# A routed expert layer on one Trainium2 core: 112 instead of 96 tokens fetched row by row, 400 columns in the dense products, one rounding moved to ScalarE

## The chip, the cores and the metric

The program runs on one core of one Trainium2 chip. The metric is the device time of one execution in microseconds, from the first to the last instruction; less is better. A run has five engines that work side by side, each through its own list of instructions in order: TensorE (PE: matrix products, with PEld for its weight loads), VectorE (DVE), ScalarE (ACT), GpSimd (POOL) and SyncE (SP, which here only issues transfers). They wait for each other by semaphores. Transfers between the main memory and the core's own memory run on 16 shared DMA engines.

## The reference

The whole program is two transformer blocks; the change lies in one layer of the first, a mixture of 16384 experts. For every token it scores two sets of 128 keys per head, takes the 16 best pairs in each of 8 heads, and so chooses 128 experts per token, each with a weight g:

```python
sv, si = lax.top_k(s, K)                                   # K = 16, two halves
cand = sv[:, :, 0, :, None] + sv[:, :, 1, None, :]
cidx = si[:, :, 0, :, None] * N_KEYS + si[:, :, 1, None, :]
top_s, sel = lax.top_k(cand.reshape(C, PEER_HEADS, K * K), K)
eidx = jnp.take_along_axis(cidx.reshape(C, PEER_HEADS, K * K), sel, axis=-1)
g = jax.nn.softmax(top_s, axis=-1)
u = u_tab[eidx]
act = jax.nn.gelu(jnp.einsum('chkd,cd->chk', u, xb).astype(jnp.float32), approximate=False)
w = (g * act).astype(xb.dtype)
return jnp.einsum('chk,chkd->cd', w, v_tab[eidx])
```

There are 512 tokens of width 1024. Both tables (u and v) have 16384 rows of 1024 numbers, 64 MB each.

## The kernel before

All of it is in one function, `peer`. The kernel treats most tokens densely: it computes the activation of all 16384 experts for each of `DTOK` tokens, multiplies it with a matrix that holds g where an expert was chosen and zero elsewhere, and multiplies that with all of v. The last `STEPS` of the 512 tokens are treated by number instead: GpSimd fetches their 128 chosen rows of u, and later of v and VectorE does the arithmetic. One fetch is an indirect DMA of 128 rows x 4 KB, one row for each partition; it is called a step here, and there are as many steps as fetched tokens. `STEPS` is 96, `DTOK` 416.

**The two dense passes.** The table u is gone through in 128 chunks of 128 experts (the U pass), then v in 128 chunks (the V pass). A chunk is a tile of 128 x 1024 weights. Every tile goes through a ring of three slots that the whole program shares (class `Feed`): SP loads it (`load_to`, into `w`) once the tile three before it is split; ACT rounds it (`round_to`, L271, `w_hi`) once it has landed and PE is done with the tile three before; another engine, here DVE, makes the rest (`split_to`, L281, `w_lo`); then PE takes it. PE works at full precision by three products for each 128 x 128 block (L316 to L318: high x high, low part of the data, low part of the weights), 24 matmuls a chunk of `DTOK` columns each.

**U pass.** After a chunk, ACT takes the gelu of the result into `Ao` (three slots; it waits until the one three before is stored) and SP stores it to main memory. Between its chunks PE also computes the key scores and builds the matrix of weights g, in blocks of 8 tokens (`gate_block`, 16 short matmuls each); DVE runs the top-k search for 128 tokens at a time (four routes, the loop over `ROUTE`), prepares the blocks (`hots`), and does all splits of the pass. Its order is written out by hand: `weights()` stands for "split the next tile", `early()` for "one step of the fetched tokens" (`first`: wait for the fetched rows, multiply with the token's row and sum). `early()` begins with the second route, once SP has spread the token rows and expert numbers over the partitions (12 transfers, issued in a row at chunk 19), and there are `EARLY` = 68 of them; the other 28 steps of u come in the V pass. POOL issues the fetches, four rows ahead at most.

**V pass.** For chunk n DVE's loop does in this order: `weighed` (gate x activation into `Wf`, L1937), one step of a fetched token (`first` or, from chunk 32 on, `second_of`), the split of tile n (L281), the rounding of the product to `Ws.hi` (L410) and its rest `Ws.lo` (L413). ACT only rounds tiles. PE waits for the rest of chunk n and the split of tile n. SP's loop has this order, and each of its waits holds all that stands behind it:

```python
for n in range(AS, NK):
    load_act(n)              # waits: chunk n - 3 weighed
    if n == AS + 1:
        load_gates(1)
    if n % QUAD == QUAD - 2 and 2 <= n // QUAD + 1 < NK // QUAD:
        load_gates(n // QUAD + 1)
    lin.ring.load_to(sp, V0 + n)   # tile n - 1; waits: tile n - 4 split
```

So tile m is issued behind the activations of chunk m+1, which wait until chunk m-2 is weighed; and once in eight chunks the gate matrices of eight chunks (1664 KB) are issued just ahead of a tile, on the same queue.

Of the kernel before, what the change touches and what calls it, by code (L numbers as in the profile page):

```python
# [35 lines left out]
F32 = mybir.dt.float32  # L36
# [8 lines left out]
P = 128  # L45
D = 1024
# [1194 lines left out]
DUP = 4  # L1241
GROUPS = ((64, 448), (32, 416))
STEPS = sum(n for n, first in GROUPS)
# [3 lines left out]
Q_WEIGHTS = 15  # L1247
EARLY = 68


def peer(kit, io):
# [4 lines left out]
    with Stage(kit, "peer") as st:  # L1256
# [35 lines left out]
        AS = 3  # L1292
        A = at("act_in", 46080, [P, AS, SEQ])

# [8 lines left out]
        share = at("shares", small + 4 * STEPS, [P, STEPS])  # L1303
        assert small + 8 * STEPS <= 46080 and 2 * DTOK * QUAD * 4 <= 26624
        group_of = [g for g in groups for _ in range(g["n"])]
# [19 lines left out]
        groups[0]["row"] = nc.alloc_sbuf_tensor_at("peer_row_here0", [P, D], F32, offset=io["mixT_at"] + 12288)  # L1325
        for g, x in enumerate(groups[1:]):
            x["row"] = st.sb(f"row_here{g + 1}", [P, D])
        total = nc.alloc_sbuf_tensor_at("peer_fn_total", [P, SEQ], F32, offset=io["mixT_at"] + 12288)
# [98 lines left out]
        with nc.Block() as block:  # L1427

            @block.sync
            def _(sp):  # L1430
# [19 lines left out]
                for c in range(NK + 1):  # L1450
                    lin.ring.load_to(sp, U0 + c + 6)
                    if c:
                        n = c - 1
                        sp.wait_ge(gelued, n + 1)
                        sp.dma_start(a_dram[n * P:(n + 1) * P, :], Ao[:, n % AS, 0:DTOK]).then_inc(a_stored[n % AS], 16)
                    if c == TURN + 3:
                        sp.wait_ge(experts_known, 2)
                        sp.wait_ge(rows_copied, 1)
                        for x in groups:
                            n, t0 = x["n"], x["first"] - (SEQ - P)  # L1460
                            for e in range(x["rep"]):
                                sp.dma_start(x["mine"][e * n:(e + 1) * n, :, :],
                                             chosen[t0:t0 + n, :, e * n:(e + 1) * n]).then_inc(spread, 16)
                                sp.dma_start(x["row"][e * n:(e + 1) * n, :], rows[t0:t0 + n, :]).then_inc(spread, 16)
                    if c == NK - 8:
                        for i in range(2):
                            sp.wait_ge(g_stored[i], 16 * len(range(i, n_slices, 2)))
                        load_gates(0)
                    if c == NK - 6:
                        for n in range(AS):  # L1470
                            sp.wait_ge(a_stored[n], 16)
                            load_act(n)
# [139 lines left out]
            def _(act):  # L1612
# [39 lines left out]
                for c in range(NK):  # L1652
# [17 lines left out]
                    act.activation(Ao[:, c % AS, 0:DTOK], ps[:, c % 2, 0:DTOK], ACT.Gelu).then_inc(gelued, 1)  # L1670
                lin.ring.round_to(act, V0 + SHARES)
                act.wait_ge(dotted, 1)
                act.activation(dots[:, :], dots[:, :], ACT.Gelu).then_inc(dots_gelued, 1)
                lin.ring.round_to(act, V0 + NK + 2)

            @block.vector
            def _(dve):
# [76 lines left out]
                def first(s):  # L1754

                    x = group_of[s]
                    dve.wait_ge(fetched[s % ROWS], 16 * (s // ROWS + 1))
                    own.step(dve.scalar_tensor_tensor(out=G[:, s % ROWS, :], in0=G[:, s % ROWS, :], scalar=1.0, in1=x["row"][:, :],
                                                      op0=ALU.mult, op1=ALU.mult, accum_out=dots[:, s:s + 1]))
                    own.wait()  # L1760
                    dve.nop().then_inc(row_used, 1)  # L1761
# [11 lines left out]
                for r, j in enumerate(ROUTE):  # L1773
# [22 lines left out]
                    for i in range(NS):  # L1796
                        own.step(dve.max_index(si[:, i, 8:16], svf[:, i, 8:16], rest[:, i, :]))
                        if i == 7:
                            weights()
                    own.wait()  # L1800
                    weights()
# [19 lines left out]
                    weights()  # L1821
                    if r:
                        early()
                    for h in range(PH):
# [42 lines left out]
                    own.link(dve.tensor_tensor(three[:, 0:2, :], eq[:, :, 0, :], eq[:, :, 1, :], ALU.add))  # L1867
                    weights()
                    dve.wait_ge(exped, r + 1)
                    own.link(dve.tensor_reduce(tot[:, :], tops[:, :, :], AX, ALU.add))  # L1870
# [23 lines left out]
                    for b in of_route[r]:  # L1894
                        weights()
                        hots(b)
                        if r:
                            early()
                dve.wait_ge(turned, ST)
                for x in groups:  # L1900
# [29 lines left out]
                for n in range(NK):  # L1930
# [26 lines left out]
                    lin.ring.split_to(dve, V0 + n + 1)  # L1957
                    dve.wait_ge(weighed, n + 1)
                    Ws.write_hi(dve, (slice(None), n % WS, slice(0, DTOK)), x).then_inc(w_hi, 1)
                    dve.wait_ge(w_hi, n + 1)  # L1960
# [1117 lines left out]
```

## Time and profile before

| | |
|---|---|
| three timed runs | 2901.66, 2902.96, 2904.36 us (median 2902.96) |
| profiled execution, first to last instruction | 2903.1 us |
| U pass in it (first to last matmul of the 128 chunks) | 347.0 to 996.5, 649.5 us |
| V pass in it | 997.5 to 1581.6, 584.1 us |
| busy share of the span: PE, DVE, ACT, POOL | 96%, 62%, 35%, 35% |

The profiled execution agrees with the timed runs, so its times can be set against them without a correction. A busy share is an average over stages: what the change is worth has to be read in the two passes. Matmuls are pipelined and their records overlap; the spacing of their starts, or busy time divided by their count in a stretch without a stall, tells how fast PE goes.

### The profile page before, as it was taken

The page shows a single profiled execution, that of the slowest core. Times are in us where ns is not written, and L with a number is a line of the kernel's source. Part 1 is how long each engine was busy: PE and PEld are TensorE (multiplying, and loading weights), DVE is VectorE, ACT ScalarE, POOL GpSimd, SP SyncE. Part 2 cuts the span into 40 slices and gives each one's busy share as a digit, 9 for nine tenths or more (in the row PEclk, how much of TensorE's full clock was granted, in tenths as well). Part 3 has the DMA queues.
Part 4 walks back from the last instruction along what each step waited for, and adds up shares of the span by engine and source line. Part 5 has one row for each costly group of instructions (what it writes and reads, how often), then busy time and mean ns, then how long its engine had stood idle before and what let it go on. Part 6 is the DMA issues. An engine that isn't in the chain of part 4 may idle for free. (4 is left out here: it accounts for less than half of the span.)

```text
span 2903.1 us, 37964 instructions
## 1 busy us (share of the span) xinstructions
PE 2784.6 (96%) x14284; PEld 2453.4 (85%) x14284; DVE 1806.9 (62%) x3383; ACT 1004.8 (35%) x1573; POOL 1006.4 (35%) x645
## 2 busy tenths in 40 slices
PE   8898999999999999999999999999999798999998
PEld 7645799999999999999998787888878677788886
DVE  5766688889888587888887653332043888242301
ACT  4355233444444222222223323222133677322222
POOL 3413300212113232333332644444433344444442
PEclk9998999999999999999999999999999899999999
DMA  3102258887969998999995232333333100233332
GB/s 128 44 1 73 80 147 250 267 256 231 299 198 345 321 336 308 321 326 322 325 322 190 88 102 79 96 102 98 95 122 102 32 1 11 77 97 93 100 100 69
DMA packets 195638, 475.71 MB, mean 164 GB/s; under 512 B 17280, under 2 KB 103936, under 8 KB 193152
## 3 DMA queue, kind: packets, MB, share of 16 engines
q1 hardware_dynamic: 114000, 343.24, 36.5%
q0 software_dynamic: 27648, 100.68, 9.9%
q10 hardware_dynamic: 53808, 29.36, 3.3%
q8 instruction: 114, 1.87, 0.3%
q14 instruction: 68, 0.56, 0.1%
HBM read 415.45 MB, written 56.62 MB: 163 GB/s over the span
## 5 line engine op out<-in xcount | busy, mean ns | idle before, releaser
L271 ACT ACTIVATE w_hi<-w 128x1024 fp32r<-128x1024 f32 (+2 forms) x485 | 506.3, 1045 | 1247.8 <-DVE ffn_gates L2176 324.4
L281 POOL TENSOR_TENSOR w_lo<-w,w_hi 128x1024 fp32r<-128x1024 f32 (+2 forms) x229 | 538.8, 2363 | 719.3 <-ACT w_hi L271 719.3
L281 DVE TENSOR_TENSOR w_lo<-w,w_hi 128x1024 fp32r<-128x1024 f32 x256 | 313.5, 1225 | 149.2 <-ACT w_hi L271 120.5
L316 PE MATMUL peer_psum<-xn_hi,w_hi 128*128 128x416 f32 x1024 | 364.9, 356 | 0.0
L316 PE MATMUL peer_psum<-peer_w_hi,w_hi 128*128 128x416 f32 x1024 | 359.3, 351 | 3.9 <-DVE peer_w_lo L413 3.1
L1491 POOL DMA_INDIRECT peer_gathered<-in_peer_u,peer_chosen_here x96 | 147.3, 1534 | 615.7 <-DVEq L1761 488.4
L317 PE MATMUL peer_psum<-xn_lo,w_hi 128*128 128x416 f32 x1024 | 360.1, 352 | 0.0
L318 PE MATMUL peer_psum<-xn_hi,w_lo 128*128 128x416 f32 x1024 | 359.9, 351 | 0.0
L317 PE MATMUL peer_psum<-peer_w_lo,w_hi 128*128 128x416 f32 x1024 | 358.4, 350 | 0.0
L318 PE MATMUL peer_psum<-peer_w_hi,w_lo 128*128 128x416 f32 x1024 | 358.3, 350 | 0.0
L316 PE MATMUL ffn_psum<-ffn_hn_hi,w_hi 128*128 128x512 f32 x704 | 275.7, 392 | 9.4 <-DVE ffn_hn_lo L633 5.6
L318 PE MATMUL ffn_psum<-ffn_hn_hi,w_lo 128*128 128x512 f32 x704 | 275.3, 391 | 0.0
L317 PE MATMUL ffn_psum<-ffn_hn_lo,w_hi 128*128 128x512 f32 x704 | 275.2, 391 | 0.0
L1491 POOL DMA_INDIRECT peer_gathered<-in_peer_v,peer_chosen_here x96 | 161.6, 1684 | 289.4 <-DVEq L1920 276.0
L316 PEld LDWEIGHTS peer_psum<-peer_w_hi,w_hi 128*128 128x128 f32 x1024 | 192.6, 188 | 6.4 <-issue 4.5
L316 PEld LDWEIGHTS peer_psum<-xn_hi,w_hi 128*128 128x128 f32 x1024 | 193.2, 189 | 1.9 <-issue 0.2
L317 PEld LDWEIGHTS peer_psum<-xn_lo,w_hi 128*128 128x128 f32 x1024 | 193.3, 189 | 1.0
L318 PEld LDWEIGHTS peer_psum<-xn_hi,w_lo 128*128 128x128 f32 x1024 | 192.9, 188 | 1.1
L317 PEld LDWEIGHTS peer_psum<-peer_w_lo,w_hi 128*128 128x128 f32 x1024 | 192.5, 188 | 0.7
L318 PEld LDWEIGHTS peer_psum<-peer_w_hi,w_lo 128*128 128x128 f32 x1024 | 192.6, 188 | 0.6
L1670 ACT ACTIVATE peer_act_out<-peer_psum 128x416 f32<-128x416 f32 x128 | 66.3, 518 | 354.4 <-PE peer_psum L318 303.6
L316 PEld LDWEIGHTS ffn_psum<-ffn_hn_hi,w_hi 128*128 128x128 f32 x704 | 133.0, 189 | 40.4 <-issue 6.4
(430 smaller groups left out, 5357.0 us busy)
## 6 DMA issues: line engine op xcount, KB each, us to landing
w<-in_peer_uT SPq DMA_DIRECT2D x128, 512.0 KB, 4.3
w<-in_peer_v SPq DMA_DIRECT2D x128, 512.0 KB, 5.5
w<-in_f_w_gu SPq DMA_DIRECT2D x88, 512.0 KB, 3.7
peer_act<-peer_act_out SPq DMA_DIRECT2D x128, 208.0 KB, 5.3
peer_gate<-peer_gates_out ACTq DMA_DIRECT2D x26, 1024.0 KB, 8.8
peer_gates<-peer_gate SPq DMA_DIRECT2D x16, 1664.0 KB, 9.5
peer_act_in<-peer_act SPq DMA_DIRECT2D x128, 208.0 KB, 4.6
w<-in_f_w_down SPq DMA_DIRECT2D x32, 512.0 KB, 3.5
```

The lines of the kernel that those rows point to most:

```text
L271: act.activation(self.hi[:, x, 0:c], self.buf[:, x, 0:c], ACT.Copy).then_inc(self.rounded, 1)
L281: eng.tensor_tensor(self.lo[:, x, 0:c], self.buf[:, x, 0:c], self.hi[:, x, 0:c].bitcast(F32), ALU.subtract).then_inc(self.split, 1)
L316: pe.matmul(out, w[0], x[0], start=start, stop=False)
L317: pe.matmul(out, w[0], x[1], start=False, stop=False)
L318: return pe.matmul(out, w[1], x[0], start=False, stop=stop)
L1491: pool.indirect_dma_start(G[:, s % ROWS, :], None, table, bass.IndirectOffsetOnAxis(here[:, 0, at0:at0 + 1], 0))\
L1670: act.activation(Ao[:, c % AS, 0:DTOK], ps[:, c % 2, 0:DTOK], ACT.Gelu).then_inc(gelued, 1)
```

## The change

A third group of 16 tokens (columns 400 to 415) joins the two groups of fetched tokens, so 112 tokens are fetched and the dense products have 400 columns. In the new group a step fetches 8 experts for each of 16 tokens, where the groups of 64 and 32 tokens fetch 2 and 4 a token. Its token rows lie in a gap of another tensor, so the product reads them by a view of 16 x 64. `EARLY` goes from 68 to 102, and the `early()` calls that this needs are added in the routes. In the V pass the rounding of the weighed activations moves from DVE to ACT.

```diff
-GROUPS = ((64, 448), (32, 416))
+GROUPS = ((64, 448), (32, 416), (16, 400))
 STEPS = sum(n for n, first in GROUPS)
 DTOK = SEQ - STEPS
-EARLY = 68
+EARLY = 102
...
                             for e in range(x["rep"]):
                                 sp.dma_start(x["mine"][e * n:(e + 1) * n, :, :],
                                              chosen[t0:t0 + n, :, e * n:(e + 1) * n]).then_inc(spread, 16)
-                                sp.dma_start(x["row"][e * n:(e + 1) * n, :], rows[t0:t0 + n, :]).then_inc(spread, 16)
+                                sp.dma_start(x["row"][e * n:(e + 1) * n, :, :],
+                                             rows[t0:t0 + n, :].rearrange("p (a b) -> p a b", a=2 * DT)).then_inc(spread, 16)
...
-                lin.ring.round_to(act, V0 + SHARES)
-                act.wait_ge(dotted, 1)
-                act.activation(dots[:, :], dots[:, :], ACT.Gelu).then_inc(dots_gelued, 1)
+
+                def high(n):
+                    act.wait_ge(weighed, n + 1)
+                    if n >= WS:
+                        lin.ring.done_by(act, V0 + n - WS + 1)
+                    act.activation(Ws.hi[:, n % WS, 0:DTOK], Wf[:, n % 2, 0:DTOK], ACT.Copy).then_inc(w_hi, 1)
+
+                for n in range(NK):
+                    lin.ring.round_to(act, V0 + n + 2)
+                    if n == SHARES - 1:
+                        act.wait_ge(dotted, 1)
+                        act.activation(dots[:, :], dots[:, :], ACT.Gelu).then_inc(dots_gelued, 1)
+                    high(n)
                 lin.ring.round_to(act, V0 + NK + 2)
...
+                    y = G[:, s % ROWS, :].rearrange("p (a b) -> p a b", a=2 * DT)
-                    own.step(dve.scalar_tensor_tensor(out=G[:, s % ROWS, :], in0=G[:, s % ROWS, :], scalar=1.0, in1=x["row"][:, :],
+                    own.step(dve.scalar_tensor_tensor(out=y, in0=y, scalar=1.0, in1=x["row"],
...
                         if i == 7:
                             weights()
+                            if r:
+                                early()
...
                     if r:
+                        early()
                         early()
...
                     weights()
+                    if r:
+                        early()
                     dve.wait_ge(exped, r + 1)
...
                         if r:
                             early()
+                            if b % 2:
+                                early()
...
-                    dve.wait_ge(weighed, n + 1)
-                    Ws.write_hi(dve, (slice(None), n % WS, slice(0, DTOK)), x).then_inc(w_hi, 1)
                     dve.wait_ge(w_hi, n + 1)
                     Ws.write_lo(dve, (slice(None), n % WS, slice(0, DTOK)), x).then_inc(w_lo, 1)
```

Where the order of instructions changes:

**ScalarE, in the V pass.** In front of the change its list there holds nothing but roundings of tiles (`w_hi<-w`); `w_in0` to `w_in2` are the arrivals of the tile in each slot, `w_done` is PE's progress.

```order
L271 ACTIVATE w_hi<-w 128x1024 [waits w_done,w_in0]
L271 ACTIVATE w_hi<-w 128x1024 [waits w_done,w_in1]
L271 ACTIVATE w_hi<-w 128x1024 [waits w_done,w_in2]
L271 ACTIVATE w_hi<-w 128x1024 [waits w_done,w_in0]
L271 ACTIVATE w_hi<-w 128x1024 [waits w_done,w_in1]
```

And now:

```order
L1681 ACTIVATE peer_w_hi<-peer_w 128x400 [waits w_done,peer_weighed]
L271 ACTIVATE w_hi<-w 128x1024 [waits w_done,w_in2]
L1681 ACTIVATE peer_w_hi<-peer_w 128x400 [waits w_done,peer_weighed]
L271 ACTIVATE w_hi<-w 128x1024 [waits w_done,w_in0]
L1681 ACTIVATE peer_w_hi<-peer_w 128x400 [waits w_done,peer_weighed]
L271 ACTIVATE w_hi<-w 128x1024 [waits w_done,w_in1]
```

The rounding of the weighed activations of chunk n (L1681) stands behind the rounding of tile n+1, which stands behind that tile's arrival.

**VectorE, in the V pass.** One turn of its loop and the beginning of the next, before:

```order
L1937 SCALAR_TENSOR_TENSOR peer_w<-peer_gates,peer_act_in 128x416 [waits peer_w_split,peer_gates_in0,peer_act_in1]
L1916 SCALAR_TENSOR_TENSOR peer_gather_sum_2385<-peer_gathered,peer_shares,peer_gather_sum_2385 128x1024 [waits peer_vector_steps,peer_expert_rows_in1]
L281 TENSOR_TENSOR w_lo<-w,w_hi 128x1024 [waits peer_vector_steps,w_rounded,w_done]
L410 CAST peer_w_hi<-peer_w 128x416 [waits peer_weighed]
L413 TENSOR_TENSOR peer_w_lo<-peer_w,peer_w_hi 128x416 [waits peer_w_rounded]
```

And now:

```order
L1960 SCALAR_TENSOR_TENSOR peer_w<-peer_gates,peer_act_in 128x400 [waits peer_w_split,peer_gates_in0,peer_act_in0]
L1939 SCALAR_TENSOR_TENSOR peer_gather_sum_2387<-peer_gathered,peer_shares,peer_gather_sum_2387 128x1024 [waits peer_vector_steps,peer_expert_rows_in2]
L281 TENSOR_TENSOR w_lo<-w,w_hi 128x1024 [waits peer_vector_steps,w_rounded,w_done]
L413 TENSOR_TENSOR peer_w_lo<-peer_w,peer_w_hi 128x400 [waits peer_w_rounded]
L1960 SCALAR_TENSOR_TENSOR peer_w<-peer_gates,peer_act_in 128x400 [waits peer_w_split,peer_gates_in0,peer_act_in1]
```

The cast is gone; the rest (`peer_w_lo`) now waits for ScalarE (`peer_w_rounded`), and the next chunk's `peer_w` stands behind it.

**VectorE, in the gate blocks of a route of the U pass.** A block before is a split, the three kinds of `hots` and one step:

```order
L281 TENSOR_TENSOR w_lo<-w,w_hi 128x1024
L1740 TENSOR_TENSOR peer_first_hot<-peer_iota,idx 128x1024
L1741 TENSOR_TENSOR peer_second_hot<-peer_iota,idx 128x1024
L1745 TENSOR_TENSOR peer_first_hot<-peer_first_hot,gate 128x1024 x2
L1758 SCALAR_TENSOR_TENSOR peer_gathered,peer_dots<-peer_gathered,peer_row_here_2392 128x1024
```

And now, two blocks:

```order
L281 TENSOR_TENSOR w_lo<-w,w_hi 128x1024
L1755 TENSOR_TENSOR peer_first_hot<-peer_iota,idx 128x1024
L1756 TENSOR_TENSOR peer_second_hot<-peer_iota,idx 128x1024
L1760 TENSOR_TENSOR peer_first_hot<-peer_first_hot,gate 128x1024 x2
L1774 SCALAR_TENSOR_TENSOR peer_gathered,peer_dots<-peer_gathered,peer_row_here_2395 128x1024 x2
L281 TENSOR_TENSOR w_lo<-w,w_hi 128x1024
L1755 TENSOR_TENSOR peer_first_hot<-peer_iota,idx 128x1024
L1756 TENSOR_TENSOR peer_second_hot<-peer_iota,idx 128x1024
L1760 TENSOR_TENSOR peer_first_hot<-peer_first_hot,gate 128x1024 x2
L1774 SCALAR_TENSOR_TENSOR peer_gathered,peer_dots<-peer_gathered,peer_row_here_2395 128x1024
```

Every second block has a second step. Each of the three routes that have steps (r = 1, 2, 3) now has 29 where it had 18: 8 more in its 16 blocks and 3 more in its search. On SyncE the spreading of the token rows at chunk 19 goes from 12 transfers to 28, in one row as before.

## Rows read from the trace of the kernel before

**Rows 1.** The page: the span of the profiled execution.

```profile
span 2903.1 us, 37964 instructions
```

**Rows 2.** Windows: length; busy (count) PE, PEld, DVE, ACT, POOL; clock, DMA share, GB/s.

```profile
347.00:996.50 649.50, 648.80 (x4045) 633.16 (x4044) 543.27 (x1378) 265.37 (x390) 111.95 (x74) 1.00 0.79 253
997.50:1581.60 584.10, 580.84 (x3100) 577.54 (x3101) 477.37 (x662) 135.79 (x129) 196.96 (x118) 1.00 0.88 311
622.00:782.00 160.00, 160.00 (x1037) 155.75 (x1036) 141.49 (x354) 67.68 (x101) 29.67 (x18) 1.00 0.82 255
890.00:935.00 45.00, 45.00 (x328) 43.30 (x327) 38.03 (x58) 21.31 (x35) 15.18 (x10) 1.00 1.02 335
1140.00:1300.00 160.00, 160.00 (x859) 159.75 (x858) 134.57 (x177) 38.19 (x36) 54.56 (x36) 1.00 0.90 320
1900.00:2010.00 110.00, 110.00 (x487) 91.12 (x486) 34.22 (x53) 25.30 (x30) 48.14 (x21) 1.00 0.33 99
```

**Rows 3.** Waits of PE in the V pass: total, times, longest.

```profile
PE peer_psum L316 <- DVE peer_w_lo L413: 3.1, 3, 1.9
```

**Rows 4.** Timeline of SP, one event of the V pass: start, length, instruction.

```profile
1330.38 0.32 SPq L1448 DMA_DIRECT2D peer_act_in<-peer_act  x1
1330.75 0.43 SPq L1442 DMA_DIRECT2D peer_gates<-peer_gate  x1
1331.22 0.43 SPq L262 DMA_DIRECT2D w<-in_peer_v  x1
```

**Rows 5.** Time from issue to landing of the tile of 1331.22.

```profile
DMA to landing us min/median/max: 11.6/11.6/11.6
```

**Rows 6.** The same for the five tiles issued from 1310 to 1327.

```profile
DMA to landing us min/median/max: 4.0/5.1/5.4
```

**Rows 7.** Timeline of ACT at the same event; brackets: idle time and its end.

```profile
1342.88 1.06 ACT L271 ACTIVATE w_hi<-w 128x1024 fp32r<-128x1024 f32 x1 [8.60 <-DMA w<-in_peer_v]
```

**Rows 8.** Timeline of DVE at the same event.

```profile
1329.26 0.59 DVE L413 TENSOR_TENSOR peer_w_lo<-peer_w,peer_w_hi 128x416 fp32r<-128x416 f32 x1
1329.77 0.59 DVE L1937 SCALAR_TENSOR_TENSOR peer_w<-peer_gates,peer_act_in 128x416 f32<-128x416 f32 x1
...
1344.04 1.23 DVE L281 TENSOR_TENSOR w_lo<-w,w_hi 128x1024 fp32r<-128x1024 f32 x1 [4.38 <-ACT w_hi L271]
```

**Rows 9.** Groups of ACT by shape, whole run: busy, mean ns, idle before.

```profile
L271 ACT ACTIVATE w_hi<-w 128x1024 fp32r<-128x1024 f32 x464 | 489.7, 1057 | 1194.7 <-DVE ffn_gates L2176 324.4 <-PE peer_psum L318 266.2 <-DMA w<-in_peer_v 210.1
...
L271 ACT ACTIVATE w_hi<-w 128x768 fp32r<-128x768 f32 x16 | 13.6, 847 | 46.8 <-PE ffn_psum L318 46.8
```

**Rows 10.** Timeline of DVE: two gate blocks of the second route, from their step.

```profile
542.21 1.22 DVE L1758 SCALAR_TENSOR_TENSOR peer_gathered<-peer_gathered,peer_row_here 128x1024 f32<-128x1024 f32 x1
...
543.58 1.23 DVE L281 TENSOR_TENSOR w_lo<-w,w_hi 128x1024 fp32r<-128x1024 f32 x1
...
548.50 1.23 DVE L281 TENSOR_TENSOR w_lo<-w,w_hi 128x1024 fp32r<-128x1024 f32 x1
```

**Rows 11.** Timeline of SP: first and last of 12 spreading transfers, tile behind.

```profile
452.67 0.73 SPq L1462 DMA_DIRECT2D peer_chosen_here<-peer_chosen  x1
...
462.70 0.59 SPq L1464 DMA_DIRECT2D peer_row_here<-peer_token_rows  x1
463.34 0.58 SPq L262 DMA_DIRECT2D w<-in_peer_uT  x1
```

**Rows 12.** Timeline of ACT just behind them: the gelu of chunk 22.

```profile
468.28 0.52 ACT L1670 ACTIVATE peer_act_out<-peer_psum 128x416 f32<-128x416 f32 x1 [4.67 <-DMA peer_act<-peer_act_out]
```

**Rows 13.** Timeline of PE: first matmul of chunk 24.

```profile
470.93 0.35 PE L316 MATMUL peer_psum<-xn_hi,w_hi 128*128 128x416 f32 x1
```

**Rows 14.** Timeline of PE and PEld in an early stage with 264 columns.

```profile
36.86 0.28 PE L316 MATMUL front_psum<-xn_hi,w_hi 128*128 128x264 f32 x1
36.98 0.29 PE L317 MATMUL front_psum<-xn_lo,w_hi 128*128 128x264 f32 x1
...
36.86 0.19 PEld L317 LDWEIGHTS front_psum<-xn_lo,w_hi 128*128 128x128 f32 x1
```

More of the change, by code:

```diff
@@ L1292, in peer @@
         AS = 3
-        A = at("act_in", 46080, [P, AS, SEQ])
+        A = at("act_in", 46592, [P, AS, SEQ])
         groups, small = [], 44032
@@ L1303, in peer @@
         share = at("shares", small + 4 * STEPS, [P, STEPS])
-        assert small + 8 * STEPS <= 46080 and 2 * DTOK * QUAD * 4 <= 26624
+        assert small + 8 * STEPS <= 46592 and 2 * DTOK * QUAD * 4 <= 26624
         group_of = [g for g in groups for _ in range(g["n"])]
@@ L1325, in peer @@
         groups[0]["row"] = nc.alloc_sbuf_tensor_at("peer_row_here0", [P, D], F32, offset=io["mixT_at"] + 12288)
-        for g, x in enumerate(groups[1:]):
-            x["row"] = st.sb(f"row_here{g + 1}", [P, D])
+        groups[1]["row"] = st.sb("row_here1", [P, D])
+        both_parts = nc.alloc_sbuf_tensor_at("peer_row_here2", [P, 2 * DT, TL], F32, offset=io["hn_hi_at"])
+        assert io["hn_lo_at"] == io["hn_hi_at"] + 4 * DT * TL and 2 * DT * (TL - SEQ) == D
+        for x in groups[:2]:
+            x["row"] = x["row"][:, :].rearrange("p (a b) -> p a b", a=2 * DT)
+        groups[2]["row"] = both_parts[:, :, SEQ:]
         total = nc.alloc_sbuf_tensor_at("peer_fn_total", [P, SEQ], F32, offset=io["mixT_at"] + 12288)
```

## The prediction

> **What bounds the kernel now.** The change lies in two passes over the expert tables, so I read those, not the average over the span of 2903.1 us [rows 1]; the timed runs' median is 0.1 us away, so sums are made against 2903.1. The windows come first [rows 2]. In both passes PE is busy nearly all the time (648.80 of 649.50 us, 580.84 of 584.10), and in a quiet stretch, 1140 to 1300, a matmul of 416 columns takes 160.00 / 859 = 0.186 us. So PE bounds both passes, and the reader could stop there. The next view is who it waits for: in the whole V pass DVE's weighed activations kept PE waiting 3.1 us, in three waits [rows 3]. That looks comfortable. But it says only that there was slack, not how much, and the change takes part of it. For that I follow one event through SP, ACT and DVE.
>
> At 1330.38 SP is released, the gate matrices are issued at 1330.75 and a tile behind them at 1331.22 [rows 4]. The tile lands 11.6 us after its issue [rows 5]; tiles with no gate load ahead need 4.0 to 5.4, median 5.1 [rows 6]. ACT stands idle for 8.60 us until this landing [rows 7], and DVE for 4.38 us until ACT's rounding [rows 8]. PE does not notice, because DVE had worked ahead. So the pass lives on a lead that every gate load uses up.
>
> **The columns.** With 512 columns the spacing is 110.00 / 487 = 0.226 us [rows 2], so a column costs (0.226 - 0.186) / 96 = 0.41 ns and sixteen 6.7 ns. There are 3072 matmuls in each pass: -20.6 us for each, as far as PE sets the pace. PEld is full too (159.75 of 160 [rows 2]), which could mean that weight loads set the pace and columns are free. They don't: with 264 columns matmuls start 0.12 us apart although each load's record is 0.19 long [rows 14], so loads overlap.
>
> **The V pass.** The new order makes a loop. ACT's rounding of weighed chunk m-1 stands behind the rounding of tile m, hence behind its arrival. DVE makes the rest of chunk m-1 after that, then weighs chunk m. Chunk m weighed releases, on SP, the tile m+2. So from one weighing to the one two chunks on, in a row: SP from release to issue 0.39 (0.37 for the activations' transfer ahead of it, 1330.38 to 1330.75 [rows 4], and 0.02 from the end of the weighing at 1330.36 [rows 8]); landing; 0.04 to ACT's start (at the event 1331.22 + 11.6 to 1342.88, 0.06); rounding 1.06 [rows 7]; ACT's new instruction; 0.10 to DVE (1343.94 to 1344.04 [rows 7, 8]); rest and weighing, 1329.26 to 1330.36 = 1.10 before [rows 8], 1.07 with 400 columns. The trace has no such ACT instruction of 400 columns; the same operation takes 1.057 us for 1024 and 0.847 for 768 [rows 9], a line that gives 0.55 at 400. The sum without the landing is 3.21.
>
> With a landing of 5.1 the loop is 8.3 us for two chunks, where PE wants 2 x 24 x 0.180 = 8.6: just hidden. But there's no spare time in it, and one tile in eight has a gate load ahead, always in the same of the two interleaved loops. Eight chunks are four rounds of it: 4 x 3.21 = 12.8, one landing of 11.2 (11.6, with 4% less to move), one of 4.0 (after such a wait the fetches have drained), two of 5.1: 38.2 us. Before it was 8 x 24 x 0.186 = 35.8; PE alone now needs 34.5. There are 14 such periods (gate loads at chunks 14, 22, ... 118): 535 us. The other 16 chunks I leave at the mean of before, 584.1 / 128 = 4.56: 73. Together 608, **+24 us** instead of -20.6. Bounds: all ordinary landings at 4.0 give 36.0 a period, 577 in all (-7); all at 5.4 and the gate's at 11.6 give 40.6, 641 (+57). DVE's own cast (0.37) is saved but lies in no loop that binds, since DVE now waits for ACT.
>
> **The U pass.** Columns: -20.6. Two gate blocks fewer: a chunk with one has 40 PE instructions at 45.00 / 328 us [rows 2], 5.49 against 4.48: -2.0. Eight more folding matmuls: at most the 0.12 of the 264-column rows each, +1.0.
>
> *SP's queue.* The 28 spreading transfers stand in a row ahead of every later tile and store. The 12 of before took 463.34 - 452.67 = 10.67 us [rows 11], 0.89 each. ACT then waited 4.67 us for a store, and its gelu of chunk 22 ended at 468.80 [rows 12]; PE needed it for chunk 24, at 470.93 [rows 13]. That was 2.1 us of cover. Sixteen more, between 0.59 (the last of the twelve [rows 11]) and 0.89 each, are 9.4 to 14.2 us; less the cover, PE loses 7 to 12: **+9.5**. POOL's first fetch waits for the same transfers, and DVE's first step for the fetch; that falls into the same stall.
>
> *DVE.* A step costs 543.58 - 542.21 = 1.37 us [rows 10]. In one route (622 to 782) DVE was idle for 160.00 - 141.49 = 18.5 us [rows 2]. Eleven more steps need 15.1, and PE's quicker columns take 31 x 0.16 = 5.0 away: 1.6 more than there is, if all of it can be used. In the blocks it is worse: DVE needs 548.50 - 543.58 = 4.92 a block [rows 10] and half a step more makes 5.6, against PE's 5.49 - 0.16 = 5.33; sixteen blocks lose 4.4, of which score chunks give some back. I take 2.7 a route, **+8** (bounds 5 and 36, by the third rival below). U: -20.6 - 2.0 + 1.0 + 9.5 + 8 = -4.1.
>
> **Sum:** 2903.1 + 24 - 4.1 = 2923 us. Fetches of u that move from the V pass to the U pass (34) are in these terms. The lowest sum of the bounds is near 2886, the highest near 2986.
>
> **Rivals.**
> *Columns decide (faster).* If landings come sooner than the rows say and the searches have room, both passes follow PE: 2903.1 - 41.2 - 2 + 1 = 2861. For it: PE's 3.1 us of waits. Against it: that needs a mean landing of 5.4 including the gate's (34.5 - 12.8 over four), where the rows give 6.4. Chance 0.08.
> *The loop just holds (faster).* With ordinary landings at 4.0 V loses no more than it gains (-7) and U does as forecast, -4, or better, -10: 2886 to 2892. The point that decides is a landing of 4.0 for every ordinary tile; in the rows it is the lowest of five. Chance 0.13.
> *The DMA engines bound the gate blocks (slower still).* A chunk with a block moves 5.49 us x 335 GB/s = 1.84 MB at a DMA share of 1.02 [rows 2]; half a step more adds 0.26 and fewer columns take 0.01 off: 2.09 MB. At the window's 335 GB/s that is 6.24 us a block, 0.9 longer than PE needs; over 48 blocks +44, of which the chunks with scores give some back: I put +36 in place of +8, 2951. Chance 0.13. The Trainium skill (DMA: Bandwidth & Descriptors, Specifications) puts the limit from main memory near 358 GB/s; by it a block would be an estimated 5.8 us and this rival some 19 us cheaper. The window's 335 at a full share lies below it.
> *Loads set the pace.* Columns then gain nothing in U: about 2923 + 20.6 = 2944. The Trainium skill (TensorE: Matmul & The Clock Gate, Back-to-back issue gap) says that load and matmul together set the spacing. The 0.12 us of [rows 14] speaks against loads as the bound. Chance 0.03.
>
> **How the numbers follow.** Forecast 0.63, its own range 2905 to 2950. A measurement of this kernel can tell about 0.2% (5.8 us) from no change. Faster: the first two rivals and a little, 0.21. Within 0.2%: the forecast's lower edge, 0.08. Slower: 0.71. The range of 2880 to 2966 leaves out the first rival and the upper ends.
>
> **What would show it.** In V, PE waits for `peer_w_lo` some 14 times, 3 to 5 us each, once in eight chunks, and DVE waits for ACT's L1681 in nearly every chunk; ACT's rounding waits for tiles. PE's spacing falls to 0.180 us between the waits. In U, one stall of 7 to 12 us near chunk 24, and waits of PE for splits or turned numbers in the routes. I am wrong if V's length is under 575 us or landings behind the gates are under 9 us.

## The result, and the profile after

The changed kernel takes 2975.26 us (median of four runs, 2972.54 to 2980.71) against 2902.64 for the kernel before (its three timed runs and one more): a ratio of 1.0253, 95% interval 1.0238 to 1.0267. It is slower, as forecast, but by 72.6 us instead of 20, and outside the range. The page and the windows of the changed kernel (columns as in [rows 2]):

```profile
span 2975.5 us, 38192 instructions
```

```profile
345.00:1008.80 663.80, 630.46 (x4013) 614.12 (x4012) 573.72 (x1435) 259.70 (x386) 151.99 (x107) 0.98 0.83 271
1010.60:1658.30 647.70, 588.44 (x3116) 583.04 (x3117) 437.59 (x523) 189.19 (x256) 222.01 (x117) 0.94 0.81 276
1290.00:1308.00 18.00, 18.00 (x102) 18.00 (x101) 12.70 (x14) 4.46 (x6) 7.70 (x4) 1.00 0.91 313
1313.00:1317.00 4.00, 3.94 (x13) 3.93 (x14) 3.79 (x6) 1.49 (x2) 1.92 (x1) 0.57 0.59 179
1317.00:1349.00 32.00, 32.00 (x180) 32.00 (x179) 23.32 (x27) 8.91 (x12) 13.47 (x7) 1.00 0.88 295
900.00:945.00 45.00, 40.87 (x291) 38.94 (x290) 42.01 (x70) 18.56 (x31) 19.51 (x14) 0.96 1.03 356
```

The first two rows are the passes. U went from 649.5 to 663.8 us, V from 584.1 to 647.7 [rows 2]. The reader should look at two columns of the second row. PE's busy time is 588 of 648 us, so PE was idle for some 60. And the clock is 0.94 where it was 1.00: even its busy time is longer than 3072 matmuls at 0.18 us (553). The waits say which engine kept PE (engine and line that waits, what for, total, times, longest):

```profile
ACT w_hi L271 <- DMA w<-in_peer_v: 196.4, 46, 10.5
DVE peer_w_lo L413 <- ACT peer_w_hi L1681: 178.1, 105, 8.3
PE peer_psum L316 <- DVE peer_w_lo L413: 60.9, 16, 5.7
...
PE peer_psum L316 <- DVE w_lo L281: 30.0, 20, 15.2
PE peer_psum L1547 <- DVE peer_three L1894: 3.4, 3, 1.1
```

The first three are of V, the last two of U. PE's 3.1 us of [rows 3] became 60.9 in 16 waits. The chain can be read upwards: the tile is late for ACT, ACT's rounding for DVE, DVE's rest for PE. One of these events in the timeline (SP, then ACT, DVE, PE: start, length, instruction, in brackets the idle time before it and its end):

```profile
1298.86 0.43 SPq L1446 DMA_DIRECT2D peer_gates<-peer_gate  x1
1299.34 0.43 SPq L262 DMA_DIRECT2D w<-in_peer_v  x1
...
1310.82 1.06 ACT L271 ACTIVATE w_hi<-w 128x1024 fp32r<-128x1024 f32 x1 [8.80 <-DMA w<-in_peer_v]
1311.79 0.52 ACT L1681 ACTIVATE peer_w_hi<-peer_w 128x400 fp32r<-128x400 f32 x1
...
1312.34 0.57 DVE L413 TENSOR_TENSOR peer_w_lo<-peer_w,peer_w_hi 128x400 fp32r<-128x400 f32 x1 [6.58 <-ACT peer_w_hi L1681]
1312.83 0.57 DVE L1960 SCALAR_TENSOR_TENSOR peer_w<-peer_gates,peer_act_in 128x400 f32<-128x400 f32 x1
...
1308.41 0.34 PE L318 MATMUL peer_psum<-peer_w_hi,w_lo 128*128 128x400 f32 x1
1313.06 0.65 PE L316 MATMUL peer_psum<-peer_w_hi,w_hi 128*128 128x400 f32 x1 [4.30 <-DVE peer_w_lo L413]
1313.51 0.54 PE L317 MATMUL peer_psum<-peer_w_lo,w_hi 128*128 128x400 f32 x1
1313.84 0.54 PE L318 MATMUL peer_psum<-peer_w_hi,w_lo 128*128 128x400 f32 x1
...
1316.70 0.34 PE L318 MATMUL peer_psum<-peer_w_hi,w_lo 128*128 128x400 f32 x1
1316.88 0.35 PE L316 MATMUL peer_psum<-peer_w_hi,w_hi 128*128 128x400 f32 x1
```

The tile behind the gates is issued at 1299.34 and rounded at 1310.82, 11.5 us later, as in [rows 5]. ACT's small rounding (0.52, estimated 0.55) stands behind it, and PE waits 4.30 us. Then comes what I had not looked for: PE's starts are 0.33 us apart, not 0.18, until 1316.5. The window from 1313 to 1317 has a granted clock of 0.57, so most of it at the lower level, 1.2 GHz; before and behind it the clock is 1.00. Over all of V, 166 spacings are of this kind (0.30 us or more with no wait ahead) and add 27.0 us; in V of the kernel before there are 10, which add 1.8.

In U, the stall near chunk 24 (SP, ACT, POOL, DVE, PE):

```profile
445.62 0.74 SPq L1466 DMA_DIRECT2D peer_chosen_here<-peer_chosen  x1
...
463.98 0.60 SPq L1468 DMA_DIRECT2D peer_row_here<-peer_token_rows  x1
464.62 0.60 SPq L262 DMA_DIRECT2D w<-in_peer_uT  x1
465.27 0.44 SPq L1459 DMA_DIRECT2D peer_act<-peer_act_out  x1
...
469.58 0.51 ACT L1675 ACTIVATE peer_act_out<-peer_psum 128x400 f32<-128x400 f32 x1 [14.53 <-DMA peer_act<-peer_act_out]
...
466.61 1.14 POOL L1496 DMA_INDIRECT peer_gathered<-in_peer_u,peer_chosen_here  x1 [130.21 <-DMA peer_row_here<-peer_token_rows]
...
472.98 1.23 DVE L1774 SCALAR_TENSOR_TENSOR peer_gathered<-peer_gathered,peer_row_here 128x1024 f32<-128x1024 f32 x1 [19.71 <-DMA peer_gathered<-in_peer_u,peer_chosen_here]
...
477.31 0.70 PE L316 MATMUL peer_psum<-xn_hi,w_hi 128*128 128x400 f32 x1 [15.16 <-DVE w_lo L281]
```

The 28 transfers take 19.0 us instead of 10.7. PE stands idle from 462.15. The gelu that it needs starts at 469.58, so by this alone it would wait some 8 us, within the forecast's 7 to 12. But PE goes on only at 477.31, and what ends its wait is DVE, whose first step had waited 19.71 us for rows that POOL could ask for at 466.61.

### The profile page after: what moved, and what is told of

Read it like the earlier page. It is cut to its first block and busy times, and to the rows that moved or that the text cites. A ratio compares the mean times of both kernels' runs of the same rounds, so it can differ in the third digit from the quotient of the medians.

```text
span 2975.5 us, 38192 instructions
## 1 busy us (share of the span) xinstructions
PE 2769.1 (93%) x14268; PEld 2436.9 (82%) x14268; DVE 1795.9 (60%) x3303; ACT 1053.6 (35%) x1697; POOL 1072.1 (36%) x677
## 3 DMA queue, kind: packets, MB, share of 16 engines
q0 software_dynamic: 32256, 117.45, 11.5%
## 5 line engine op out<-in xcount | busy, mean ns | idle before, releaser
L316 PE MATMUL peer_psum<-peer_w_hi,w_hi 128*128 128x400 f32 x1024 | 363.4, 355 | 61.0 <-DVE peer_w_lo L413 60.9
L316 PE MATMUL peer_psum<-xn_hi,w_hi 128*128 128x400 f32 x1024 | 357.8, 349 | 30.0 <-DVE w_lo L281 30.0
L317 PE MATMUL peer_psum<-peer_w_lo,w_hi 128*128 128x400 f32 x1024 | 360.4, 352 | 0.0
L318 PE MATMUL peer_psum<-peer_w_hi,w_lo 128*128 128x400 f32 x1024 | 359.7, 351 | 0.0
L1496 POOL DMA_INDIRECT peer_gathered<-in_peer_u,peer_chosen_here x112 | 161.5, 1442 | 538.9 <-DVEq L1777 399.6
L317 PE MATMUL peer_psum<-xn_lo,w_hi 128*128 128x400 f32 x1024 | 351.9, 344 | 0.0
L318 PE MATMUL peer_psum<-xn_hi,w_lo 128*128 128x400 f32 x1024 | 351.7, 343 | 0.0
L1496 POOL DMA_INDIRECT peer_gathered<-in_peer_v,peer_chosen_here x112 | 212.5, 1897 | 372.0 <-DVEq L1943 356.4
L1675 ACT ACTIVATE peer_act_out<-peer_psum 128x400 f32<-128x400 f32 x128 | 64.8, 506 | 375.9 <-PE peer_psum L318 195.7
L413 DVE TENSOR_TENSOR peer_w_lo<-peer_w,peer_w_hi 128x400 fp32r<-128x400 f32 x128 | 73.6, 575 | 178.1 <-ACT peer_w_hi L1681 178.1
```

The costliest lines, as they stand in the source:

```text
L316: pe.matmul(out, w[0], x[0], start=start, stop=False)
L317: pe.matmul(out, w[0], x[1], start=False, stop=False)
L318: return pe.matmul(out, w[1], x[0], start=False, stop=stop)
L413: return dve.tensor_tensor(self.lo[at], src, self.hi[at].bitcast(F32), ALU.subtract)
L1496: pool.indirect_dma_start(G[:, s % ROWS, :], None, table, bass.IndirectOffsetOnAxis(here[:, 0, at0:at0 + 1], 0))\
```

## The experiments

Lengths of the passes are read from the profiled execution of each kernel, the whole from the timed runs; "times before" is the ratio to runs of the kernel before that were taken beside them (medians 2900.9 to 2904.1 us). My first theory: the loop through ScalarE makes V's loss, with a term for the clock behind each stall; its rival was contention with the other tokens' fetches. Four kernels tell them apart.

**VectorE rounds again.**

```diff
-                    act.activation(Ws.hi[:, n % WS, 0:DTOK], Wf[:, n % 2, 0:DTOK], ACT.Copy).then_inc(w_hi, 1)
...
+                    dve.wait_ge(weighed, n + 1)
+                    Ws.write_hi(dve, (slice(None), n % WS, slice(0, DTOK)), x).then_inc(w_hi, 1)
                     dve.wait_ge(w_hi, n + 1)
```

> The changed kernel with one part undone: VectorE rounds the weighed activations again; 112 tokens, 400 columns and the order of the U pass stay. If the loop through ScalarE made the loss of the V pass, its waits and the low clock behind them go: V falls from 647 us to 560 to 572 (128 chunks of 4.32 us are 553, and some 0.5 to 1 us at each of 14 gate loads), U stays at 663, the whole comes to 2890 to 2900. Rival: the landings got longer by the other tokens' fetches, and the rounding's place does not matter: V stays over 620, the whole over 2945.

2906.47 us, 1.0024 times before (1.0013 to 1.0034). V and PE's waits in it:

```profile
1012.50:1588.20 575.70, 561.45 (x3117) 557.21 (x3117) 471.00 (x643) 135.98 (x129) 203.17 (x116) 1.00 0.87 311
```

```profile
PE peer_psum L316 <- DVE peer_w_lo L413: 14.2, 14, 1.8
```

V loses 72 us of its 647.7 and the clock is back at 1.00; the rival is out. V is 4 us above what I expected and the whole 6: with quicker columns twelve of the gate loads still cost PE 0.5 to 1.7 us each (chunks 29, 37, ... 117). And it says of the rest of the change that the 16 tokens alone bring nothing, because U stays at 665.

**ScalarE's rounding alone, in the kernel before.** The edit is that of the change, without its tokens.

```diff
+                for n in range(NK):
+                    lin.ring.round_to(act, V0 + n + 2)
...
+                    high(n)
...
-                    Ws.write_hi(dve, (slice(None), n % WS, slice(0, DTOK)), x).then_inc(w_hi, 1)
```

> The kernel before with one part added: ScalarE rounds the weighed activations, behind the next tile; 96 tokens, 416 columns. If the loop is the cause by itself: U stays at 649.5 us, V rises from 584 by 14 stalls of some 3.4 us (14.4 for the two chunks at a gate load, less 2 x 4.48, less a lead of 2) and by some 2 us of half-speed matmuls behind each, to 655 to 665; the whole comes to 2970 to 2985. Rival: at 4.48 us a chunk the loop has room (8.3 against 9.0) and regains a lead between gate loads, so that V gains less than 25 us; the whole stays under 2930.

2983.03 us, 1.0283 times before (1.0266 to 1.03).

```profile
995.40:1659.20 663.80, 610.68 (x3103) 600.68 (x3103) 444.28 (x542) 190.88 (x256) 226.88 (x119) 0.95 0.81 274
```

V is 663.8 us, within what the loop and its clock term gave (U is 652.1): the rounding alone makes the loss, with 416 columns too.

**The order on ScalarE.**

```diff
                 for n in range(NK):
-                    lin.ring.round_to(act, V0 + n + 2)
...
                     high(n)
+                    lin.ring.round_to(act, V0 + n + 2)
```

> The changed kernel with two lines of ScalarE swapped in the V pass: the rounding of chunk n's weighed activations stands ahead of the rounding of tile n+2 instead of behind it. If it is the order that makes the loop (not the engine): V as with the rounding on VectorE or a little less, 556 to 572 us, the whole 2885 to 2900, waits of VectorE for ScalarE's rounded activations under 40 us in all. Rival: the hand-over through ScalarE costs by itself, at each chunk: V over 600, the whole over 2925.

2900.23 us, 0.9997 times before (0.9987 to 1.0007).

```profile
1012.50:1578.80 566.30, 560.70 (x3117) 560.34 (x3117) 428.99 (x523) 190.71 (x256) 152.07 (x117) 0.99 0.89 316
```

Two lines swapped give back 81 us of V, and VectorE's wait for ScalarE's rounded activations, 178.1 us in the changed kernel, is gone; the whole lies at the upper edge of what I expected. So it is neither the engine nor the hand-over, but what the small rounding stands behind. This V is 9 us shorter than with VectorE's rounding: in the right order the change on ScalarE is worth something.

**The gates in five pieces.**

```diff
-                    if n % QUAD == QUAD - 2 and 2 <= n // QUAD + 1 < NK // QUAD:
-                        load_gates(n // QUAD + 1)
+                    if n % QUAD >= 2 and n % QUAD < 7 and 2 <= n // QUAD + 1 < NK // QUAD:
+                        load_gates(n // QUAD + 1, n % QUAD - 2)
```

> The changed kernel, but the 1600 KB of gates come as five transfers of 320 KB, one ahead of each of five tiles, in place of one ahead of one tile. If the late tile behind the gates starts each stall, and the clock drop behind it is what my sum lacked: no landing over 8 us, no wait of PE over 2 us, the clock in V back over 0.98 from 0.94, V 570 to 600 us, the whole 2898 to 2928. Rival: the loop binds by its bytes, however they are ordered: the idle time only spreads over more chunks, V over 620, the whole over 2945.

2918.27 us, 1.0063 times before (1.0046 to 1.008).

```profile
1010.20:1595.60 585.40, 569.10 (x3116) 557.36 (x3117) 438.47 (x523) 189.39 (x256) 221.53 (x117) 0.99 0.89 306
```

```profile
PE peer_psum L316 <- DVE peer_w_lo L413: 17.8, 23, 5.4
...
PE peer_psum L316 <- DVE peer_w_lo L413: 10.5, 21, 1.4
```

The first wait row is of all of V, the second from 1040 on: one long wait is left at the start of the pass, the others are at most 1.4 us. The same bytes in smaller pieces cost V 62 us less, and the clock is 0.99. The loop holds between gate loads, as its sum said, but for waits of up to 1.4 us; it breaks at the gates.

**The clock.** PE gets matmuls to do where it waits:

```diff
+                    if n % QUAD == 4 and n >= 20:
+                        for i in range(18):
+                            pe.matmul(ps[:, 0, 0:DTOK], xn.hi[:, 0, 0:P], xn.hi[:, 0, 0:DTOK], start=False, stop=False)
                     whi, wlo = lin.ring.take(pe, V0 + n)
```

> The changed kernel as it is, with 18 matmuls more (3.2 us) ahead of PE's wait in each of the 13 chunks of the V pass where it stalls (they add products to the output that do not belong there). They take only time in which PE waits, so the wait for data is the same; what they take away is the idle PE. If the matmuls at half speed behind each stall (27 us in V) come from the idle time before them, and were the term that my sum lacked: nearly none is left, the clock in V over 0.98, V 620 to 628 us in place of 647, the whole 2946 to 2956. Rival: the slow stretch lies beside the loop and costs nothing by itself, so that the waits grow by as much: V over 640, the whole over 2966.

2964.83 us, 1.0216 times before (1.0194 to 1.0238).

```profile
1013.30:1642.20 628.90, 612.16 (x3368) 607.54 (x3369) 436.52 (x523) 189.35 (x256) 222.35 (x117) 0.99 0.83 285
```

```profile
PE peer_psum L316 <- DVE peer_w_lo L413: 18.2, 13, 5.5
```

The waits that are left (18.2 us) and the 13 x 18 matmuls in the former waits (42.1 us) are together 60.3, as the 60.9 of the changed kernel: the data came no sooner. Yet V is 18.8 us shorter, and the half-speed spacings, by the same count, add 6.0 us instead of 27.0. So the slow matmuls come from the idle time before them and cost what they take. The edit puts the matmuls into 14 chunks (n = 20 to 124), one more than expected: at chunk 124 PE has no wait in either kernel, so these 18 take 3.2 us of V, which is most of what lies between the 21.0 us of slow matmuls saved and the 18.8, and why V is just above its range. The whole missed its range by 9 us: outside V this execution was 7.6 us longer than that of the changed kernel (U 2.6, the rest behind and between the passes), where nothing was edited. I don't know why.

Now U, on the kernel with ScalarE's lines swapped (U 665.6 us, whole 2900.23).

**GpSimd spreads.**

```diff
-                    if c == TURN + 3:
-                        sp.wait_ge(experts_known, 2)
...
-                                sp.dma_start(x["mine"][e * n:(e + 1) * n, :, :],
...
+                pool.wait_ge(experts_known, 2)
+                pool.wait_ge(rows_copied, 1)
...
+                        pool.dma_start(x["mine"][e * n:(e + 1) * n, :, :],
+                                       chosen[t0:t0 + n, :, e * n:(e + 1) * n]).then_inc(spread, 16)
...
                 pool.wait_ge(spread, n_spread)
```

> Base of this and the next three: the changed kernel with ScalarE's two lines swapped (U 665 us, V 566, whole 2900). Here GpSimd issues the 28 spreading transfers in place of SyncE; VectorE's order stays. My theory of the 15 us stall near chunk 24: two waits in a row, of which SyncE's row is the first (it would hold PE 7.6 us by itself, ScalarE's gelu of chunk 22 at 469.6 against 462.0) and VectorE's wait for its first fetched rows, which stands ahead of the split of tile 24, the later one. Then this kernel gains nothing: the stall stays at 13 us or more (GpSimd may be slower, to 25), U 661 to 675, the whole 2896 to 2910. Rival, my prediction's reading: the stall is SyncE's alone and VectorE's wait falls into it: the stall shrinks below 5 us, U 650 to 656, the whole 2885 to 2891.

2878.17 us, 0.9916 times before (0.9895 to 0.9937). U, PE's waits in it, then GpSimd's first and last transfer and first fetch:

```profile
344.50:990.80 646.30, 632.02 (x4013) 616.15 (x4012) 573.76 (x1435) 259.52 (x386) 165.74 (x135) 0.99 0.85 279
```

```profile
PE peer_psum L316 <- DVE w_lo L281: 13.1, 18, 2.9
```

```profile
426.72 0.83 POOL L1502 DMA_DIRECT2D peer_chosen_here<-peer_chosen  x1 [90.90 <-ACT peer_token_rows L1669]
...
441.19 0.57 POOL L1504 DMA_DIRECT2D peer_row_here<-peer_token_rows  x1
...
447.35 1.04 POOL L1486 DMA_INDIRECT peer_gathered<-in_peer_u,peer_chosen_here  x1 [5.59 <-DMA peer_row_here<-peer_token_rows]
```

The stall is gone (no wait over 2.9 us), the gain is larger than the rival's too, and my theory missed: GpSimd begins 19 us earlier than SyncE did, as nothing stands ahead on its queue, and needs 0.54 us a transfer. The fetch starts at 447.35 instead of 466.61, so both waits vanish at once. The outcome doesn't tell them apart. The next kernel does.

**VectorE's first steps later.**

```diff
                         if i == 7:
                             weights()
-                            if r:
+                            if r > 1:
                                 early()
```

(twice; two `early()` more near the end of the pass.)

> SyncE issues the spreading as before, but VectorE's two earliest steps are taken from the second route's search and added near the end of the U pass. Theory of two waits: VectorE no longer stands at the stall, SyncE's row is left, and PE's stall falls from 15.5 to 7 to 9 us: U 656 to 660, the whole 2891 to 2895. Rival (SyncE alone): nothing changes, U 663 to 667.

2892.11 us, 0.9964 times before (0.9946 to 0.9981); U is 656.6.

```profile
469.43 0.67 PE L316 MATMUL peer_psum<-xn_hi,w_hi 128*128 128x400 f32 x1 [7.67 <-ACT peer_act_out L1675]
```

PE's wait falls from 15 us to 7.67, and what ends it is now ACT's gelu. Two waits, one behind the other: SyncE's queue holds PE for 7.7 us and VectorE's step for as much again.

**Both.** The two edits above together.

> Both: GpSimd spreads and VectorE's first steps come later. Theory of two waits: the stall goes, under 2 us; U 648 to 652 us, the whole 2883 to 2889. If GpSimd takes over 45 us for the 28 transfers VectorE waits again at its first step and U is 655 or more.

2877.18 us, 0.9919 (0.9898 to 0.9939), U 644.8: 3 us below the expected range, the whole 6 below it, and the same as with GpSimd's spreading alone.

**Short second steps.** The new argument is the width in units of 64 numbers, 16 of them a row.

```diff
                             if b % 2:
-                                early()
+                                early(1)
```

> The 24 second steps of the gate blocks multiply 64 of 1024 numbers of each fetched row (the rest is left out); their fetches stay. If VectorE's time is the bound in the blocks (5.6 us a block in the mean, its splits ending 0.05 us ahead of PE): a block goes at PE's 5.3 us, the wait of 3.1 us near chunk 111 goes, the three routes lose 12 to 20 us in all, U 645 to 653, the whole 2880 to 2888. Rival, my third: the DMA engines bound the blocks (a share of 1.03, 356 GB/s in 900 to 945): the bytes are the same, and U stays over 660.

2881.71 us, 0.9934 times before (0.9916 to 0.9952). U and the last blocks of the fourth route:

```profile
345.10:991.50 646.40, 625.93 (x4013) 612.71 (x4012) 550.39 (x1435) 260.40 (x386) 123.67 (x107) 0.99 0.84 279
...
899.00:943.00 44.00, 43.05 (x293) 42.25 (x293) 33.41 (x58) 20.21 (x31) 12.23 (x12) 1.00 1.05 386
```

U loses 19 us with all its fetches left, 17 of them in the three routes. VectorE bounded the blocks; the engines of the DMA carried the same bytes, loads and stores together, at 386 GB/s.

**Steps shared out anew** (on the kernel with both moved).

```diff
-EARLY = 102
+EARLY = 100
...
-                            if b % 2:
+                            if b % 2 and r < 3:
...
-                    if ahead[0] in (NK - 6, NK - 9):
+                    if ahead[0] % 2 or ahead[0] == NK - 4:
                         early()
```

> The version with GpSimd's spreading, later first steps and swapped lines, with VectorE's steps of u shared out anew: the fourth route's gate blocks lose their 8 second steps; some 6 go to the chunks behind the routes, 2 to the V pass. If VectorE's time bounds the blocks: the fourth route goes from 163 to 153 to 157 us, the end of the pass stays at 56 to 58, U 637 to 641, V unchanged, the whole 4 to 9 us faster than the 2877 of that version. Rival: the chunks behind the routes then lack DMA (two fetches in 4.3 us are over 390 GB/s) and lose what the route wins: the whole within 3 us of it.

2872.2 us, 0.9904 times before (0.9883 to 0.9925), the lowest of all (its interval and that of the kernel it is built on overlap).

```profile
342.00:978.40 636.40, 628.31 (x4013) 613.56 (x4012) 571.77 (x1431) 260.15 (x386) 168.14 (x133) 0.99 0.84 281
980.80:1546.90 566.10, 562.23 (x3117) 561.85 (x3117) 431.05 (x527) 191.03 (x256) 155.14 (x119) 0.99 0.89 318
```

The fourth route took 153.9 us instead of 163.3, and the end of the pass 57.3 instead of 56.4.

**The cures without the tokens.** The kernel before, with two edits shown above: GpSimd's spreading, and ScalarE's rounding with `high(n)` ahead of `round_to`.

> The kernel before (96 tokens, 416 columns) with the cures that the experiments found: GpSimd spreads, ScalarE rounds the weighed activations ahead of the next tile. If PE bounds both passes there (0.187 to 0.19 us a matmul), there is little to cure: U 646 to 650, V 578 to 584, the whole 2894 to 2903, and the 16 tokens more are worth 15 to 25 us, by their columns. Rival: the cures themselves made the gain and the tokens nothing: the whole 2880 or less.

2909.78 us, 1.0027 times before (1.0013 to 1.0041): no gain; U, V and the whole lie 2, 5 and 7 us above the expected ranges.

```profile
345.30:997.30 652.00, 651.30 (x4045) 635.52 (x4044) 538.17 (x1368) 265.27 (x390) 118.31 (x85) 0.99 0.79 251
999.20:1588.70 589.50, 585.23 (x3103) 581.58 (x3103) 434.82 (x542) 192.21 (x256) 139.03 (x119) 0.99 0.88 309
```

PE is busy for all but 0.7 us of U and 4.3 of V: with 416 columns there is next to nothing to cure. V's 5 us over before is PE's own pace, 4.52 us a chunk where the kernel before took 4.48; what changed the pace isn't shown. So the gain of the last version over before is that of the 16 tokens, once their three costs are gone (the moved steps of VectorE are not in this kernel, but PE has no waits there that they could cure).

## Why the prediction was wrong

**Direction and place were right.** V falls behind by a loop through ScalarE's rounding that breaks once in eight chunks, and U's gain in columns is eaten. The alternatives that ended faster fell, as did the bound by the DMA engines and by weight loads (matmuls of 400 columns start 0.180 us apart between waits).

**V: the sum lacked the clock.** I gave a period of eight chunks 38.2 us and V 608, which is 553 for the columns and 55 above them. PE's waits were 60.9, and the landings were as taken: the four of one loop sum to 24.7 us a period, those of the other to 25.9 (means of eleven periods), where I had 25.4. The failed step is the period of 38.2 beside the sentence "PE alone now needs 34.5": they hold PE at full speed through all stalls. The period was 40.9 us (twelve of them between the ends of PE's waits at 1109.25 and 1599.96). Behind the waits PE ran at 1.2 GHz for a while, 27.0 us in all; the other 7 us are small pieces, 4.9 of them in the last chunk, where the folding stands (my sum had its +1.0 in U). Filling the waits took 21.0 of the 27.0 away and brought the period to 39.0. Why doesn't a slow stretch hide inside the loop? Because between gate loads the loop needs less than PE (8.3 us against 8.64 for two chunks) and PE is the one that sets the pace there: what it loses is lost. In V of the changed kernel the chunks between stalls start 4.32 us apart, which is 24 x 0.180, and ScalarE's roundings of tiles wait longer for PE than for tiles:

```profile
ACT w_hi L271 <- PE peer_psum L318: 246.2, 80, 5.2
```

The Trainium skill (TensorE: Matmul & The Clock Gate, Why this matters for your kernels) warns of idle time between bursts of matmuls, since the clock falls back to its lower level. The trace agrees: 0.57 from 1313 to 1317, right behind a wait of 4.30 us.

One reading of the rows was too narrow. [rows 5] and [rows 6] show one late tile behind the gates, but in the kernel before the next two, issued at 1334.8 and 1338.9, also took 11.6 and 9.7 us to land, and in the changed kernel the next one took 10.0 behind the 11.5. So in the changed kernel both of the interleaved loops have a late tile in each period, not only one of them. The sum stands, since each has just one.

**U, the stall: 16.7 us instead of 9.5** (chunks 22 to 24 took 29.7 us, before 13.6 less 0.6 for the columns). Of it, 1.4 us are again slow matmuls, those of chunk 24 behind the wait. SyncE's part was right: PE waited 7.7 us for ACT with VectorE out of the way, in my 7 to 12. The wrong sentence is that the fetch and VectorE's first step fall "into the same stall". They follow it: the fetch starts when the last transfer has landed, and VectorE stands at its step with the split of tile 24 behind it.

**U, VectorE's steps: 25 us instead of 8.** From the starts of chunks 25, 53, 84 and 115, with 0.2 us a chunk for the columns, the three routes cost 6, 6 and 13 us more than before, where I took 2.7 each. The fourth route, before and after (columns as in [rows 2]; VectorE's busy time is the third of the five):

```profile
781.99:937.90 155.91, 155.91 (x1004) 152.07 (x1004) 138.39 (x315) 65.51 (x97) 33.36 (x20) 1.00 0.82 263
790.11:952.47 162.36, 153.47 (x1005) 148.60 (x1005) 150.12 (x318) 64.50 (x97) 48.40 (x33) 0.99 0.89 295
```

PE was never idle there before and is idle for 8.9 us now. A pair of blocks has the length I worked out, 11.2 us:

```profile
551.61 1.22 DVE L281 TENSOR_TENSOR w_lo<-w,w_hi 128x1024 fp32r<-128x1024 f32 x1
...
557.91 1.23 DVE L281 TENSOR_TENSOR w_lo<-w,w_hi 128x1024 fp32r<-128x1024 f32 x1
...
562.84 1.23 DVE L281 TENSOR_TENSOR w_lo<-w,w_hi 128x1024 fp32r<-128x1024 f32 x1
```

5.6 us a block, with PE's 5.3. But the search lost time too (waits of some 2 and 1 us in each route). The fourth route has no score chunks among its blocks that give anything back, and behind it VectorE makes the folding matrices, for which PE now waits 2.9 us; a lead had covered them. The short second steps took 17 us off the three routes, so VectorE's time is most of it. It was inside my bounds of 5 and 36; I chose near the low end.

**The third rival, by the DMA engines, is out.** It rested on the 335 GB/s of a full window as a limit, and about the same window reached 356 with the change and 386 with shorter steps. The Trainium skill (DMA: Bandwidth & Descriptors, Specifications) puts the limit of main memory near 358 GB/s for a core, half of what two share. The 386 over 44 us, loads and stores together with one core running, lie above it, and the measurement decides.

**The columns** gave 0.20 us a chunk in U where I took 0.16 (chunks without a block went from 4.52 to 4.32): 5 us in favour. In V they gave the 0.16 (4.48 to 4.32).

**The sum:** V 39.6 us and U 18.4 above the forecast, the stages around them 5.6 below: 2923 + 52.4 is the span of 2975.5. What isn't settled is the 5 us or so by which untouched stages differ from one execution to another.

## What to carry to other kernels

A stall of the matrix engine costs more than its wait: price the slower matmuls behind it as well, above all where that engine sets the pace between stalls. An instruction handed to an idle engine inherits all the waits of that engine's queue, so put it ahead of the one that waits for memory: the same two lines in the other order were worth 75 us. And when several waits meet at one place, ask whether the second starts before the first has ended; a wait whose cause begins only there adds to it.

## What the runs showed of the hardware

After PE's wait of 4.30 us ten matmuls started 0.33 us or more apart; over V 166 such spacings. In the kernel with VectorE's rounding, with 14 waits of at most 1.8 us, V's granted clock was 1.00. The DMA engines moved 386 GB/s over 44 us at a share of 1.05. GpSimd's queue issued a small transfer within the core each 0.54 us, SyncE's each 0.68 to 0.89 (19.0 us for 28, and [rows 11] for 12).
